# Keys normed once in the input projection, a dense state with joined decays, and outputs turned to rows inside the RWKV mixer

## What was changed

The keys are copied a second time when their four chunks are turned to rows in the input projection; there VectorE scales, squares, sums and scales them by the norm, GpSimd takes the power, and they are stored once as rows. The mixer loads them as a third part of `rk` and drops its own norms. The state `H` becomes 128x256 without the zeros, one addition and one multiplication by the product of the decay at the end of this tile and at the start of the next of its direction; ScalarE spreads it into `Hp`. The mixer turns its output to rows with four transposes and a second copy, and the closing phase no longer does. Nothing is computed for the state after the last tile.

```diff
-        power = ph.sb("power", [P, TILES])
+        power = ph.sb("power", [P, 2 * TILES])
+        spare = x[:].rearrange("p r n -> p (r n)")
+        keys = spare[:, 0:4 * T].rearrange("p (n t f) -> p n t f", n=4, f=P)
+        key_row = spare[:, 4 * T:4 * T + RW_W]
+        kn = ph.sb("kn", [P, 4, 2 * TILES])
...
+                        if 4 <= c < 8:
+                            act.activation(keys[:, c - 4, t0 // P:(t0 + n) // P, :].rearrange("p t f -> p (t f)"),
+                                           tbank[g][:, 0:n], ACT.Copy)
                         act.activation(tb[:, j, t0 // P:(t0 + n) // P, :].rearrange("p t f -> p (t f)"),
                                        tbank[g][:, 0:n], ACT.Copy).then_inc(t_ev, 1)
...
+                def by_head(n):
+                    return keys[:, n].rearrange("p t (h n) -> p (t h) n", n=RW_N)
+                def key_sums(n):
+                    if n == 0:
+                        dve.wait_ge(row_l, 16)
+                    nlink(dve.tensor_tensor(keys[:, n], keys[:, n], key_row[:, n * P:(n + 1) * P].unsqueeze(1).broadcast_to([P, TILES, P]), ALU.mult))
+                    nlink(dve.tensor_tensor(sqs, keys[:, n], keys[:, n], ALU.mult))
+                    nlink(dve.tensor_reduce(kn[:, n], sqs.rearrange("p t (h n) -> p (t h) n", n=RW_N), AX.X, ALU.add))
+                    dve.tensor_scalar(kn[:, n], kn[:, n], 1e-12, None, ALU.add).then_inc(kn_in, 1)
+                def key_scale(n):
+                    dve.wait_ge(kn_root, n + 1)
+                    dve.tensor_tensor(by_head(n), by_head(n), kn[:, n].unsqueeze(2).broadcast_to([P, 2 * TILES, RW_N]), ALU.mult).then_inc(kn_r, 1)
...
                     if CONV0 < c <= CONV0 + 8:
                         head_norm(c - 1)
+                        if CONV0 + 2 <= c < CONV0 + 6:
+                            key_sums(c - CONV0 - 2)
                         head_scale(c - 1)
+                        if CONV0 + 2 <= c < CONV0 + 6:
+                            key_scale(c - CONV0 - 2)
...
                     h = c - CONV0 - 2
                     if 0 <= h < 2 * GD_H:
                         pool.wait_ge(norm_in, h + 2)
-                        pool.tensor_tensor(rn[:], rn[:], power[:], ALU.pow).then_inc(rooted, 1)
+                        pool.tensor_tensor(rn[:], rn[:], power[:, 0:TILES], ALU.pow).then_inc(rooted, 1)
+                    n = h - 1
+                    if 0 <= n < 4:
+                        pool.wait_ge(kn_in, n + 1)
+                        pool.tensor_tensor(kn[:, n], kn[:, n], power[:], ALU.pow).then_inc(kn_root, 1)
...
-        H = ph.sb("H", [P, 2, 4, P])
+        H = ph.sb("H", [P, 2, 4, RW_N])
+        Hs = ph.sb("Hs", [P, 4, RW_N])
+        ecc = ph.sb("ecc", [P, 4])
...
-                    sp.dma_start(rk[:].rearrange("p a c -> p (a c)"), zt[row_of(i):row_of(i) + P, 0:2 * RW_W]).then_inc(rk_l, 16)
+                    sp.dma_start(rk[:, 0:2].rearrange("p a c -> p (a c)"), zt[row_of(i):row_of(i) + P, 0:2 * RW_W]).then_inc(rk_l, 16)
+                    sp.dma_start(rk[:, 2], a["rw_kn"][row_of(i):row_of(i) + P, :]).then_inc(rk_l, 16)
...
-                    pe.wait_ge(hp, i + 1)
+                    if i > 1:
+                        pe.wait_ge(hp, 2 * (i - 1))
                     pe.wait_ge(v_l[i % 2], 16 * (i // 2) + 16)
                     if i > 0:
-                        pe.wait_ge(h_read, 2 * i)
+                        pe.wait_ge(h_read, min(i, NT - 2))
...
-                                mm = pe.matmul(bank[1][64 * e:64 * e + 64, c], left[:, c], right[:, c], start=n == 0, stop=n == 1,
+                                mm = pe.matmul(bank[1][64 * e:64 * e + 64, 64 * q:64 * q + 64], left[:, c], right[:, c], start=n == 0, stop=n == 1,
                                                skip_group_check=True)
                     mm.then_inc(h_mm, 1)
+                def turn_out(i):
+                    pe.wait_ge(yt_ev, i + 1)
+                    for q in range(4):
+                        mm = pe.transpose(bank[0][:, q * P:(q + 1) * P], yT[:, q, :], ident)
+                    mm.then_inc(y_tr, 1)
...
                         decay_sums(s + 4)
+                    if have(s):
+                        turn_out(s)
...
-                def squares(i):
-                    act.wait_ge(kk_r, i + 1)
-                    if i > 0:
-                        act.wait_ge(n_sum, i)
-                    act.activation(sqr[:], kk[:], ACT.Square).then_inc(sq_r, 1)
+                def state_back(i):
+                    act.wait_ge(h_done, i + 1)
+                    for e in range(2):
+                        half = slice(64 * e, 64 * e + 64)
+                        act.activation(Hp[half, i % 2, :, half], H[half, i % 2], ACT.Copy).then_inc(hp, 1)
...
-                        if s > 0:
-                            act.wait_ge(y_st, 16 * s)
-                        act.activation(yT[:].rearrange("p q t -> p (q t)"), bank[0][:], ACT.Copy).then_inc(y_ev, 1)
+                        act.activation(yT[:].rearrange("p q t -> p (q t)"), bank[0][:], ACT.Copy).then_inc(yt_ev, 1)
...
+                        act.wait_ge(y_tr, s + 1)
+                        if s > 0:
+                            act.wait_ge(y_st, 16 * s)
+                        act.activation(y[:], bank[0][:], ACT.Copy).then_inc(y_ev, 1)
...
-                    if have(s + 4):
-                        squares(s + 4)
+                    if have(s) and have(s + 2):
+                        state_back(s)
...
-                def state_scaled(i):
-                    dve.tensor_tensor(Hp[:, d], H[:, d], per_head(ec[:, i % 5], P), ALU.mult).then_inc(hp, 1)
-                def key_norm(i):
-                    dve.wait_ge(rk_l, 16 * i + 16)
-                    dve.tensor_tensor(kk[:], rk[:, 1], rows[:, 0], ALU.mult).then_inc(kk_r, 1)
-                def key_sums(i):
-                    dve.wait_ge(sq_r, i + 1)
-                    link(dve.tensor_reduce(norm[:], heads(sqr[:], 64), AX.X, ALU.add))
-                    dve.tensor_scalar(norm[:], norm[:], 1e-12, None, ALU.add).then_inc(n_sum, 1)
...
                 def state(i):
                     d = i % 2
+                    if i > 1:
+                        dve.wait_ge(hp, 2 * (i - 1))
                     dve.wait_ge(h_mm, i + 1)
-                    dve.wait_ge(hp, i + 1)
-                    for e in range(2):
-                        half = slice(64 * e, 64 * e + 64)
-                        dve.tensor_tensor(H[half, d, :, half], heads(bank[1][half, :], P)[:, :, half], Hp[half, d, :, half],
-                                          ALU.add).then_inc(h_read, 1)
-                    dve.wait_ge(h_read, 2 * i + 2)
-                    dve.tensor_tensor(H[:, d], H[:, d], per_head(ec[:, i % 5], P), ALU.mult).then_inc(h_done, 1)
+                    if (i + 2) // 2 == TP:
+                        link(dve.memset(H[:, d], 0.0))
+                        dve.sem_inc(h_read, 1)
+                        dve.sem_inc(h_done, 1)
+                        return
+                    dve.wait_ge(ec_r, i + 3)
+                    link(dve.tensor_tensor(ecc[:], ec[:, i % 5], ec[:, (i + 2) % 5], ALU.mult))
+                    dve.tensor_tensor(Hs[:], heads(bank[1][:, 0:4 * RW_N], RW_N), H[:, d], ALU.add).then_inc(h_read, 1)
+                    dve.wait_ge(h_read, i + 1)
+                    dve.tensor_tensor(H[:, d], Hs[:], per_head(ecc[:], RW_N), ALU.mult).then_inc(h_done, 1)
                     dve.wait_ge(h_done, i + 1)
...
                 def gated_keys(i):
-                    dve.wait_ge(n_root, i + 1)
-                    link(dve.tensor_tensor(heads(kkn[:], 64), heads(kk[:], 64), per_head(norm[:], 64), ALU.mult))
-                    dve.scalar_tensor_tensor(ik[:], th[:, 1], 1.0, kkn[:], ALU.add, ALU.mult).then_inc(ik_r, 1)
+                    dve.scalar_tensor_tensor(ik[:], th[:, 1], 1.0, rk[:, 2], ALU.add, ALU.mult).then_inc(ik_r, 1)
                     dve.wait_ge(ik_r, i + 1)
                 def operands(i):
                     if i > 0:
                         dve.wait_ge(tr, 4 * i - 2)
                     dve.wait_ge(dec_r, 3 * i + 1)
-                    dve.tensor_tensor(alpha[:], kkn[:], dec[:, 2], ALU.mult).then_inc(ops, 1)
+                    dve.tensor_tensor(alpha[:], rk[:, 2], dec[:, 2], ALU.mult).then_inc(ops, 1)
...
-                        if n == 2 and have(i + 2):
-                            key_norm(i + 2)
...
-                def turn_heads(i):
-                    for q in range(4):
-                        mm = pe.transpose(bank[7][:, q * P:(q + 1) * P], yo[:, i % 3, 0, 0, q * P:(q + 1) * P], ident)
-                    mm.then_inc(y_tr, 1)
...
-                def heads_back(i):
-                    if layer:
-                        return
-                    act.wait_ge(y_tr, i + 1)
-                    act.activation(yo[:, i % 3, 0, 0], bank[7][:], ACT.Copy).then_inc(y_back, 1)
```

(103 more changed lines are left out.)

26 lines of the change are left out of this document (3 added, 23 removed).

## The computation

```python
def l2_normalize(x):
...
def rwkv7_scan(r, w, k, v, kk, a):
    def step(state, inp):
        r_t, w_t, k_t, v_t, kk_t, a_t = inp
        sa = jnp.einsum('...vk,...k->...v', state, kk_t)
        state = (state * w_t[..., None, :] - sa[..., :, None] * (kk_t * a_t)[..., None, :]
                 + v_t[..., :, None] * k_t[..., None, :])
        return state, jnp.einsum('...vk,...k->...v', state, r_t)
...
def rwkv7_bidir(z, mu, w0, w_up, a0, a_up, g_up, k_k, k_a, r_k, gn_g, gn_b):
...
    kk = l2_normalize(heads(k * k_k)).astype(f32)
    k_dir = k[:, :, None, :] * (1.0 + (iclr - 1.0) * k_a)
    y = rwkv7_scan(...)
    y = bidir_merge(jnp.moveaxis(y, 0, 2))
...
```

## Baseline

| what | value |
|---|---|
| time, median of 3 runs | 3545.58 us (3545.33 to 3550.03) |
| profiled execution, its own time | 3543.14 us |
| its span | 3541.2 us, granted TensorE clock 0.926 |
| busy over the span | PE 3075.5 us (87%), DVE 1977.4 us (56%), ACT 1247.6 us (35%), POOL 544.6 us (15%) |
| 1000 to 1100 us (RWKV mixer) | PE 88.75, DVE 94.38, ACT 51.46, POOL 18.54 us busy; granted clock 0.88 |
| 400 to 500 us (input projection) | PE 98.44, DVE 70.18, ACT 22.82, POOL 13.19 us busy; granted clock 1.00 |
| GpSimd's power in the input projection (L648), each | 1.97 us |
| weights of a chunk, issue to landing (median) | 4.7 us |

### Its profile

How to read it: one execution, slowest core, us unless ns; L and a number is a source line. 1 busy time by engine, 2 the same in 40 slices (tenths; PEclk the granted TensorE clock), 3 DMA queues, 4 the chain that set the end, 5 groups by cost and what they waited for, 6 DMA issues and landing times. The chain is left out here.

```text
span 3541.2 us, 43909 instructions
## 1 busy us (share of the span) xinstructions
PE 3075.5 (87%) x15784; PEld 1828.7 (52%) x15784; DVE 1977.4 (56%) x4144; ACT 1247.6 (35%) x3004; POOL 544.6 (15%) x508
## 2 busy tenths in 40 slices
PE   8999999679898986994996999969978889699994
PEld 4555555347676775883454444424434445444441
DVE  3886685489999965994667000045437734401016
ACT  1112222245555534763562212212246623112213
POOL 0000100111111102120000110011036700010005
PEclk9999999879898977997997999989989999699998
DMA  8444224611111102334333999943234332499986
GB/s 270 162 159 146 60 81 155 197 42 39 39 39 39 38 16 90 138 110 150 119 113 117 352 391 374 364 166 136 91 113 141 102 125 96 167 391 364 364 302 220
DMA packets 358570, 582.25 MB, mean 164 GB/s; under 512 B 48806, under 2 KB 253654, under 8 KB 358250
## 3 DMA queue, kind: packets, MB, share of 16 engines
q1 hardware_dynamic: 285720, 345.84, 29.8%
q0 software_dynamic: 34560, 123.41, 9.7%
q10 hardware_dynamic: 38100, 110.51, 8.0%
HBM read 455.02 MB, written 124.68 MB: 164 GB/s over the span
## 5 line engine op out<-in xcount | busy, mean ns | idle before, releaser
L364 PE MATMUL inp__bank<-inp__hT,inp__w 128*128 128x512 f32 (+1 forms) x1536 | 559.5, 523 | 1.0 <-DVE inp__hT L508 1.0
L2778 PE MATMUL moe__bank<-kept__weights,moe__xT 128*128 128x512 f32 x1024 | 456.8, 599 | 20.2 <-DMA kept__weights<-in_moe_w_up_dram 16.0
L364 PEld LDWEIGHTS inp__bank<-inp__hT,inp__w 128*128 128x128 f32 x1536 | 289.2, 190 | 254.2 <-issue 240.0
L2778 PEld LDWEIGHTS moe__bank<-kept__weights,moe__xT 128*128 128x128 f32 x1024 | 190.8, 191 | 244.6 <-issue 242.7
L2200 PE MATMUL close__bank<-kept__weights,kept__catT 128*128 128x512 f32 x640 | 288.2, 604 | 24.3 <-ACT kept__catT L2312 13.9
L2896 DVE TENSOR_TENSOR moe__hid<-moe__sg,moe__bank 128x256 f32<-128x256 f32 x64 | 26.9, 421 | 485.3 <-ACT moe__sg L2839 485.3
L2795 PE MATMUL moe__bank<-moe__wdn,moe__hidT 128*128 128x512 f32 x512 | 230.4, 593 | 2.9 <-ACT moe__hidT L2843 2.9
L3192 PE MATMUL cq__bank<-kept__w_in,cq__hT 128*128 128x512 f32 x480 | 211.3, 597 | 2.9 <-DVE cq__hT L3328 2.9
L2200 PEld LDWEIGHTS close__bank<-kept__weights,kept__catT 128*128 128x128 f32 x640 | 121.1, 194 | 168.1 <-issue 160.1
L433 ACT ACTIVATE inp__z<-inp__bank 128x512 f32<-128x512 f32 (+1 forms) x96 | 50.4, 525 | 404.9 <-PE inp__bank L364 404.9
L525 DVE SCALAR_TENSOR_TENSOR inp__acc_m<-inp__wv,inp__c_silu,inp__acc_m 128x1024 f32<-128x1024 f32 x140 | 179.7, 1284 | 4.5
(11 more groups left out here) (479 smaller groups left out, 5666.6 us busy)
## 6 DMA issues: line engine op xcount, KB each, us to landing
kept__weights<-in_moe_w_gate_dram SPq DMA_DIRECT2D x64, 1024.0 KB, 8.9
kept__weights<-in_moe_w_up_dram SPq DMA_DIRECT2D x64, 1024.0 KB, 15.1
moe__wdn<-in_moe_w_down_dram ACTq DMA_DIRECT2D x64, 1024.0 KB, 8.4
inp__wv<-in_ada_w_dram SPq DMA_DIRECT2D x10, 4096.0 KB, 16.1
scratch_y_rows<-moe__y ACTq DMA_DIRECT2D x64, 512.0 KB, 8.8
scratch_zt<-inp__tb SPq DMA_DIRECT2D x32, 640.0 KB, 4.9
inp__w<-in_ab_w_in_dram POOLq DMA_DIRECT2D x31, 512.0 KB, 4.7
rwkv__rk<-scratch_zt SPq DMA_DIRECT2D x20, 512.0 KB, 3.9
```

Source lines behind the costliest of these rows:

```text
L364: mm = pe.matmul(zbank[j][g][:, 0:n], w[:, j, k, :], hT[:, k, t0:t0 + n], start=k == 0, stop=k == KC - 1)
L2778: mm = pe.matmul(bank[2 + j][:], xT[:, j, k, :], wgu[:, j, k].rearrange("p a n -> p (a n)"), start=k == 0, stop=k == KC - 1)
```

## Expected

The prediction took VectorE to pace the mixer, with TensorE next at 27.2 us a step; 55 (mixer) + 6 (closing phase) - 12 (input projection) = 49 us less, giving 3496 us, range 3476 to 3517 us.

## On the chip

Change in run time: -2.3%.

The changed kernel takes 3467.18 us (median of 4 runs, 3463.89 to 3470.32) against 3547.78 us: ratio 0.9773, 95% interval [0.9756, 0.979], about 80 us less. In the profiled executions it is 74.3 us (spans of 3541.2 and 3466.9 us).

What follows compares the result with a forecast made beforehand.

Steps and rivals of the forecast that it cites:

- the mixer's term: RWKV mixer: a step falls from 29.95 to 27.2 us, 2.75 us times 20 steps, 55 us less.
- VectorE paces the mixer: Mixer step: VectorE, 94% busy, sets the pace; it loses 3.4 us net and alone would need 26.3 us.
- TensorE is next: Mixer step: TensorE wins back at most its 3.62 us wait and gains four transposes; the step is taken as 27.2 us.
- ScalarE's second copy: Mixer step: ScalarE's second output copy, about 0.6 us, stands in the chain of copies that releases the products.
- the closing phase loses a turn and a copy per tile: Closing phase: one turn and one copy fewer per tile, guessed at 6 us less.
- the input projection loses 12 us: Input projection: weights issued behind a second 2 us power land 2.5 to 3.5 us late in four chunks, 12 us more.

## Looking back

### Why the prediction was right in its direction and too small

The direction and the main gain, VectorE's work in the mixer, were right. 49 us were forecast (55 in the mixer and 6 in the closing phase, less 12 in the input projection) and about 80 us measured (ratio 0.9773 [0.9756, 0.979]; 74.3 us in the profiled executions), outside the range. Measured were 67, 24 and 19: the mixer's term was 12 us too small, the closing phase's 18, and the loss 7 too small, which hid a part of both. The main cause of the measured outcome: VectorE set the mixer's steady steps before and sets them still, so each microsecond taken from it there came back in full. The usual step went from 29.70 to 26.33 us. With the turn of the outputs alone it was 29.70; with the dense state as well, 28.49 (VectorE's passes there say 1.2 us less); with the keys as well, 26.33 (2.2 us less). Over the phase that is 67 us, of which 64 lie in the 19 distances between GpSimd's 20 receptance rows (the product of receptance and bonus weights, once a step). The closing phase, without the turn and in its new order, gives 24 us more, and the keys cost 19 us in the input projection.

1. Forecast: VectorE paces the mixer and loses 3.4 us a step net. This held. Measured 3.37 us. VectorE's waits for others are 0.3 us in 380 us before and none after. That VectorE alone was put at 26.3 us, just what was measured, is luck in part: it was counted down from a step of 29.95 us, an odd one where 29.70 is usual, and 0.3 us of gaps were added to the 3.4, which did not come.

2. Forecast: TensorE is next, wins back no more than its 3.62 us wait, and holds the step at 27.2 us. This failed; the step became 26.33 us. The forecast took TensorE's row of work as fixed in length and read a wait as all the room there was; it also took that wait, seen in one step, for one in every step, while it stood in every other. The timeline of the kernel before already spoke against it:

```profile
982.99 2.00 PE L1035 MATMUL rwkv__bank<-rwkv__Xs,rwkv__XT 128*128 128x64 f32 x16
```

```profile
1013.89 3.67 PE L1035 MATMUL rwkv__bank<-rwkv__Xs,rwkv__XT 128*128 128x64 f32 x16
```

The same 16 products took 2.00 us in every other step and 3.67 us in those between, and the steps were of one length within 0.3 us. The granted clock behind the long wait, the third column from the right:

```profile
1014.00:1018.00 4.00, 4.00 (x36) 3.88 (x37) 3.93 (x7) 0.59 (x2) 1.10 (x1) 0.50 0.00 0
```

It fell to 0.50, the lower of TensorE's two levels, 1.2 GHz, inside the 3.62 us wait (0.53 from 1009 to 1010 us) and stayed there until 1022 us. So a part of TensorE's 26.5 us of busy time a step was slow clock, which it could afford: in the changed kernel it is 24.7 us, with 0.6 us of transposes more. This agrees with the Trainium skill, "TensorE: Matmul & The Clock Gate", section "HAM oscillation — how this bites in real kernels", which tells that waits between bursts put TensorE back to its slow clock again and again. In the changed kernel these products take about 2.0 us in all 14 steps between 830 and 1185 us, though the clock still falls at other places for a short time (0.67 from 1024 to 1026 us). Two runs bear it out: with the products of the state for the output done twice in the kernel before, 3.2 us more TensorE work a step, all steps but one, of 31.00 us, kept their length, and with the output's transposes done three times in the changed kernel, 0.87 us more, the usual step stayed at 26.33 us. The mean clock over 220 us of the mixer rose from 0.90 to 0.98 with the change and also with those doubled products. What starts each slow stretch stays open: one was seen behind waits of only 0.49 and 0.50 us.

3. Forecast: ScalarE's second copy, 0.6 us, stands in the chain that releases the products. This failed. With the turn alone added to the mixer its step stayed at 29.70 us. The copy took its 0.6 us, but VectorE, which sets the step, did not wait for it.

4. Forecast: the closing phase loses a turn and a copy per tile, a guess of 6 us. The mechanism was right as far as it went, the term was 24 us. The turn stood in TensorE's own row of work, which sets the tile there: 0.60 us of transposes plus 0.78 us of waiting for ScalarE's copy before the gate product, 1.38 us, and about 0.4 us of another wait that the new order fills. A tile went from 20.92 to 18.95 us. The start of the phase gave more than the guess by itself: the gate product, which had waited until the first two tiles were turned and copied back, began 8.6 us earlier, and the first output was ready 13 us earlier. With the old order and no turn the phase took 273.0 us against 268.7, so the order is 4 of the 24. The guess had no row of the closing phase behind it.

5. Forecast: the input projection loses 12 us, as the weights are issued behind a 2 us power. This was right in direction, 18.8 us were measured. Two sizes were off, the power and the room that VectorE had. The timeline of the changed kernel:

```profile
353.01 4.70 POOL L690 TENSOR_TENSOR inp__kn<-inp__kn,inp__power 128x20 f32<-128x20 f32 x1 [1.51 <-DVE inp__kn L622]
...
357.67 0.93 POOL L682 DMA_DIRECT2D inp__w<-in_ab_w_in_dram  x1
357.81 1.49 DVE L627 TENSOR_TENSOR inp__x<-inp__x,inp__kn 128x1280 f32<-128x1280 f32 x1 [3.49 <-POOL inp__kn L690]
...
362.87 18.30 PE L378 MATMUL inp__bank<-inp__hT,inp__w 128*128 128x512 f32 x45 [5.32 <-DMA inp__w<-in_ab_w_in_dram]
```

The power takes 4.70 us, not 2, so the issue moved by 7.4 us, not by 4.8. TensorE waits 5.32 us for the first late chunk and 0.4, 3.9 and 2.0 us for the next three, 11.6 us in all. That this is near the 12 of the forecast is luck, as the forecast had 2.5 to 3.5 us in each. Behind the three longer waits TensorE worked for some 3 us at a granted clock of 0.50, and the 48 products there took 18.95 to 19.15 us instead of 17.35, another 5 us. The second size: VectorE was idle for 6.7 us of an 18.8 us chunk and now needs 21.6 us, with four more passes of 1.49 us and 3.5 us of standing still until GpSimd's power is done. With the weights issued ahead of that power, 11.1 of the 18.8 us stayed, and three issues of weights in a row came 21.6 us apart, while VectorE waited for nothing but the power. So the late issue is about 7.6 us, and the longer loop through VectorE and GpSimd holds the chunks with keys back even without it; no run took VectorE's wait away alone.

The mixer's last steps vary by themselves. From the last receptance row to the next mixer they took 94.4 us in the changed kernel and 86.6 us with the weights issued ahead of the power, although the mixer of these two is the same to the last instruction; with the output's transposes done three times, which is more work, it was 82.9 us. Before it was 97.4 us, and 89.4 with the turn alone, at a granted clock that is 0.50 in some stretches of one and not of the other. Why is left open. So the 67 us of the mixer could as well be 74, and no difference of some 10 us or less that lies in the last steps is a result here; the distances between receptance rows don't have this spread.

### What to carry to other kernels

Before you name a second engine as the new bound, look whether its row of work is of fixed length: if equal instructions of it take nearly twice as long in some steps while the steps are equal, it has room, and its busy share overstates its need. Look at more than one step, too. The better sign of the bound here was the engine that waited for nobody. Work moved to a phase costs or gives what it does to that phase's own bound, so take a row from each phase that a change touches, the one that it leaves too; and where an engine both computes and issues loads, ask what its longest instruction holds up.

### What the runs showed of the hardware

- GpSimd's power on 128x10 elements took 1.97 us in the kernel before, where VectorE stood waiting for it, and 3.14 us in the changed kernel, where VectorE ran passes with two inputs on 128x1280 beside it. On 128x20 it took 4.70 us, the first 1.3 us of them beside such a pass. The Trainium skill, "GPSIMD Engine Reference", section "1. Specifications", says that GpSimd shares its SBUF interfaces with VectorE and meets contention from VectorE instructions with two SBUF inputs. The two times of the 128x10 power agree with that; no run here takes the neighbour away with all else the same.
- In the kernel before, the granted clock of TensorE dropped to 0.50 in every other mixer step, at a mean of 0.90 over 880 to 1100 us, and the step's length did not show it (29.69 to 29.71 us, one of 29.95).
